# A chunked recurrence's triangular matrices, from 64 columns to 32, and one product with the block inverse

## The chip, the core and the metric

One core of a Trainium2 chip runs the whole program. The metric is device time in microseconds, the median of several executions. Engines: PE (matrix products), DVE (vector), ACT (scalar), POOL, SP (starts transfers). A matrix product of 32-bit floats is two passes on PE, and each pass is one weight load and one product: four instructions for one `pe.matmul` of the code.

## What is computed

Two layers follow each other on 256 tokens of width 1024: a mixture-of-experts block, and a block with an RWKV-7 recurrence beside block-sparse attention. The change is in the recurrence alone:

```python
def step(state, inp):
    r_t, w_t, k_t, v_t, a_t, b_t = inp
    sa = jnp.einsum('bhvk,bhk->bhv', state, a_t)
    state = (state * w_t[:, :, None, :] + sa[..., None] * b_t[:, :, None, :]
             + v_t[..., None] * k_t[:, :, None, :])
    return state, jnp.einsum('bhvk,bhk->bhv', state, r_t)
state0 = jnp.zeros((B, H, N, N), f32)          # B 1, H 8, N 64
_, y = lax.scan(step, state0, inputs)          # 256 steps
```

## The kernel before

The kernel does not run 256 steps. It cuts the tokens into two tiles of 128 (`tt` 0 and 1), each tile into four chunks of 32 (`CH`). Within a chunk, what the tokens do to one another is a strictly lower triangular 32x32 matrix M for each head, and the answer needs the inverse of I - M. M is cut into two diagonal blocks of 16 (`SUB`), called Mb, and the block off the diagonal, Mo. The diagonal part's inverse U is built from powers: P2 = Mb², P4, P8, and U = (I + Mb)(I + P2)(I + P4)(I + P8), with each power and each factor one round of products on PE and one of copies or sums on DVE and ACT. Then the right-hand side x0 is solved in three products: X1 = U x0, X2 = Mo X1, X = X1 + U X2.

The eight heads run as two batches `b` of four heads `m`. Tokens lie on partitions, so 128 partitions hold four chunks. The matrices are kept in blocks of 64 rows by 64 columns (two chunks, with zeros between them), two side by side on the partitions (`PAIRS`, `pair_rows`). So each matmul of the inverse is a 64x64 tile of PE's array with 64 moving columns, and a head takes two of them.

PE's order is written by hand, and PE works through it strictly. `tensor_steps` lists it for the semaphore counts; `scalar_steps` and `vector_steps` do the same for ACT and DVE. For one tile:

- `products` (m, lines 1163 to 1177): M and the r-by-b products, from the 64 key features. `key_products` (nk, 1179 to 1190): the same against k. Both for tile 0 stand ahead of the attention's product with v (L1205), except `key_products(0, 1)`, which writes the banks that attention used and so waits until ACT and DVE have emptied them (L1794, L2503).
- `squares_of` (p2, L1217 and L1221); p4 (L1244, L1248) with nv (L1255, the key matrix times v); p8 (L1266, L1269); du (L1279).
- x1 (L1289), x2 (L1298), x3 (L1307); then `rT_part` (L1320), `states` (L1336, L1340, L1344), `outputs` (L1353, L1357).
- A chain over the four chunks, one product for the next state (L1383) and one for the output (L1389), each waiting for DVE's `next_state` (L2566). In tile 0 the `products` of tile 1 are put between its links.

On DVE: `masks` (L2485, L2490, L2491) cut M into Mb, the transposed MA and MoT; the NK mask (L2508); U's updates (L2514, L2515, L2521); X = X1 + X3 (L2527); rT (L2532). In tile 1 `y_spread(0)` (L2445 to L2449, five steps that wait on each other) stands between U's last update and L2527. On ACT: the copies of P2, P4, P8 (L1817, L1818, L1825, L1835), x0 (L1829), X1 (L1841), X2 (L1845). On POOL: `powers_sum` (L2759), I + Mb transposed, behind the splits of weights (L2766). After the recurrence DVE normalizes the output (L2445 to L2473), then PE turns it (L1412) and the rest follows.

PE's program here is straight-line code, read from memory while it runs; there are loops in the expert stage and in the last stage.

Of the kernel before, what the change touches and what calls it, by code (L numbers as in the profile page):

```python
# [16 lines left out]
P = 128  # L17
# [64 lines left out]
CONSTS2 = [("sub_before", HD), ("subT_before", HD), ("chunkT_upto", HD), ("off_subT", HD), ("chunkT_before", HD), ("chunkT_upto2", HD),  # L82
           ("head_ones", P), ("head_col", 2), ("chunk_start", T), ("ident64", HD), ("inv_freq", ROT)]
# [24 lines left out]
def constants2():  # L108
# [4 lines left out]
    chunk, sub = own // CH == near // CH, own // SUB == near // SUB  # L113
# [3 lines left out]
        "sub_before": sub & (near < own), "subT_before": sub & (own < near), "chunkT_upto": chunk & (own <= near),  # L117
        "off_subT": chunk & ~sub & (own < near), "chunkT_before": chunk & (own < near), "chunkT_upto2": chunk & (own <= near),
        "head_ones": row // HD == col // HD, "head_col": row // HD == np.arange(2)[None, :],
        "chunk_start": np.tile(t % CH != 0, (P, 1)), "ident64": own == near,  # L120
# [5 lines left out]
def program(nc, A, out):  # L126
    ctx = ExitStack()
    with ctx:
# [216 lines left out]
        for b, a in enumerate((rt, ring[:, 2 * WBUF:4 * WBUF])):  # L345
            names = "Mb MA MoT NK P2 PU X1 X2".split()
            parts = [(4, HD), (4, 2, HD), (4, HD), (4, 2, HD), (4, HD), (4, 2, HD), (4, P), (4, P)]
# [125 lines left out]
        tensor_rest = ([("nk", 1), ("p4", 0), ("nv", 0), ("p4", 1), ("nv", 1)] + both_of("p8 du x1 x2 x3")  # L473
                       + [("rT", 0), ("fh", 0), ("rT", 1), ("fh", 1)])
        tensor_steps = [step for tt in range(TT) for step in tensor_head[tt] + [("p2", b) for b in FIRST_BATCH[tt]] + tensor_rest]
        scalar_rest = [("P4", 0), ("x0", 0), ("P4", 1), ("x0", 1)] + both_of("P8 X1 X2")
        vector_rest = both_of("NK U2 U4 U8 X3 rT")
# [215 lines left out]
        def _(pe):  # L693
# [468 lines left out]
            pair_rows = lambda c2: slice(c2 * HD, (c2 + 1) * HD)  # L1162

            def products(tt, b):

                B = quad(tt, b)
                for i2 in range(2):
                    for c2 in PAIRS:
                        i, rows, cols = 2 * b + i2, pair_rows(c2), slice(tt * P + c2 * HD, tt * P + (c2 + 1) * HD)
                        for half in range(2):  # L1170
                            k = slice(half * HD, (half + 1) * HD)
                            pe.matmul(B[2 + half][rows, i2 * HD:(i2 + 1) * HD], ar[k, i, 0, cols], b_hat[k, i, cols],
                                      start=i2 == 0, stop=True, skip_group_check=True)
                        for half in range(2):
                            k = slice(half * HD, (half + 1) * HD)
                            ins = pe.matmul(B[2 + half][rows, (1 + i2) * P:(2 + i2) * P].rearrange("p (w t) -> p w t", w=2),
                                            b_hat[k, i, cols], ar[k, i, :, cols], start=False, stop=True, skip_group_check=True)
                ins.then_inc(rec_done, 1)

            def key_products(tt, b):  # L1180

                B = quad(tt, b)
                for i2 in range(2):
                    for c2 in PAIRS:
                        i, rows, cols = 2 * b + i2, pair_rows(c2), slice(tt * P + c2 * HD, tt * P + (c2 + 1) * HD)
                        for half in range(2):
                            k = slice(half * HD, (half + 1) * HD)
                            ins = pe.matmul(B[half][rows, i2 * P:(i2 + 1) * P].rearrange("p (w t) -> p w t", w=2),
                                            k_hat[k, i, cols], ar[k, i, :, cols], start=i2 == 0, stop=True, skip_group_check=True)
# [19 lines left out]
            for tt in range(TT):  # L1209
                def squares_of(b):  # L1210
# [1648 lines left out]
```

## Time and profile before

| what | us |
|---|---|
| median of 3 runs | 1459.88 (1458.36 to 1462.13) |
| span of the profiled execution | 1457.0 |
| recurrence, first `products` to the last product of the chain | 1160.5 to 1218.7 |

The profiled execution has a span of 1457.0 us and is the only one with rows; its own device time is not listed apart from that span, and the median is 2.9 us above the span. The profile is read from its span: all times in rows are microseconds from its start. The recurrence is 58 us of it. Before it lie the expert layer and the projections, after it the output projections and the feed-forward layer.

### The profile page before, as it was taken

The page shows a single profiled execution, that of the slowest core. Times are in us where ns is not written, and L with a number is a line of the kernel's source. Part 1 is how long each engine was busy: PE and PEld are TensorE (multiplying, and loading weights), DVE is VectorE, ACT ScalarE, POOL GpSimd, SP SyncE. Part 2 cuts the span into 40 slices and gives each one's busy share as a digit, 9 for nine tenths or more (in the row PEclk, how much of TensorE's full clock was granted, in tenths as well). Part 3 has the DMA queues.
Part 4 walks back from the last instruction along what each step waited for, and adds up shares of the span by engine and source line. Part 5 has one row for each costly group of instructions (what it writes and reads, how often), then busy time and mean ns, then how long its engine had stood idle before and what let it go on. Part 6 is the DMA issues. An engine that isn't in the chain of part 4 may idle for free.

```text
span 1457.0 us, 23773 instructions
## 1 busy us (share of the span) xinstructions
PE 1388.7 (95%) x10233; PEld 792.7 (54%) x10233; DVE 551.3 (38%) x993; ACT 355.8 (24%) x517; POOL 92.4 (6%) x45
## 2 busy tenths in 40 slices
PE   9999999999999999899898998999999999999998
PEld 8653333333333333333333333333979998899997
DVE  5871211111111111111111111213989658777767
ACT  4630101100100010010000000102765543444452
POOL 0000000000000000000000000002000050132232
PEclk9999999999999999999999999999999999999999
DMA  9999999999999999999999999998544114255552
GB/s 374 366 388 413 430 431 431 424 435 432 427 426 434 430 432 425 436 432 431 430 425 432 429 428 434 432 427 367 183 145 145 70 51 161 87 201 188 184 191 86
DMA packets 35045, 491.38 MB, mean 337 GB/s; under 512 B 4144, under 2 KB 4656, under 8 KB 10320
## 3 DMA queue, kind: packets, MB, share of 16 engines
q1 hardware_dynamic: 34848, 490.47, 81.6%
q8 instruction: 42, 0.69, 0.2%
q10 hardware_dynamic: 144, 0.13, 0.0%
q14 instruction: 11, 0.09, 0.0%
HBM read 489.54 MB, written 1.05 MB: 337 GB/s over the span
## 4 chain that ended last, share of the span: by engine, by line
PE 71%; DMA 24%; DVE 2%; ACT 1%; issue 1%; SPq 0%; DVEq 0%
PE bank L957 20%; DMA ring<-in_w_exp 15%; PE bank L986 10%; PE bank L697 8%; DMA work<-in_w_exp 8%; PE bank L698 8%; PE bank L699 8%; PE bank L908 3%; PE bank L896 2%; PE bank L814 2%; ACT spare L1611 1%; PE bank L916 1%; PE bank L977 1%; DMA ring<-in_w_qkv 1%; PE bank L972 1%
## 5 line engine op out<-in xcount | busy, mean ns | idle before, releaser
L957 PE MATMUL bank<-ring,spare 128*64 128x512 f32 x1344 | 302.2, 602 | 22.2 <-DMA ring<-in_w_exp 22.0
L2168 DVE TENSOR_SCALAR work<-bank 128x512 f32<-128x512 f32 x32 | 22.1, 692 | 737.5 <-PE bank L957 737.5
L957 PEld LDWEIGHTS bank<-ring,spare 128*64 128x64 f32 x1344 | 97.3, 138 | 214.7 <-issue 182.1
L986 PE MATMUL bank<-ring,spare 128*64 128x512 f32 x672 | 148.8, 595 | 14.7 <-ACT spare L1611 14.7
L698 PE MATMUL bank<-work_parts,ring_parts 128*128 128x256 f32 x568 | 158.1, 278 | 0.0
L1607 ACT ACTIVATE work<-work 128x512 f32<-128x512 f32 x32 | 20.2, 631 | 531.9 <-DVE work L2168 531.9
L957 PE MATMUL bank<-work,spare 128*64 128x512 f32 x576 | 129.7, 600 | 5.8 <-DMA work<-in_w_exp 5.8
L698 PEld LDWEIGHTS bank<-work_parts,ring_parts 128*128 128x128 f32 x568 | 107.0, 188 | 1.1
L986 PEld LDWEIGHTS bank<-ring,spare 128*64 128x64 f32 x672 | 46.9, 137 | 103.1 <-issue 87.4
L697 PE MATMUL bank<-hn_hi,ring_parts 128*128 128x256 f32 x352 | 98.1, 279 | 0.0
L699 PE MATMUL bank<-hn_hi,ring_parts 128*128 128x256 f32 x352 | 96.5, 274 | 0.0
L957 PEld LDWEIGHTS bank<-work,spare 128*64 128x64 f32 x576 | 42.5, 137 | 87.5 <-issue 84.6
L1613 ACT COPY work<-bank 128x512 f32<-128x512 f32 x32 | 18.7, 585 | 231.4 <-PE bank L986 231.4
L908 PE MATMUL bank<-work 64*128 64x512 f32 x264 | 74.3, 641 | 0.7 <-ACT work L1613 0.7
L1871 ACT CAST ring_parts<-ring 128x2048 fp32r<-128x2048 f32 (+1 forms) x44 | 63.6, 1472 | 41.9 <-PE bank L699 41.9
L2785 POOL TENSOR_TENSOR ring_parts<-ring,ring_parts 128x1024 fp32r<-128x1024 f32 x22 | 56.9, 2585 | 190.0 <-ACT ring_parts L1871 190.0
L986 PE MATMUL bank<-work,spare 128*64 128x512 f32 x288 | 64.1, 594 | 4.7 <-ACT spare L1611 4.7
L697 PEld LDWEIGHTS bank<-hn_hi,ring_parts 128*128 128x128 f32 x352 | 65.8, 187 | 1.3 <-issue 0.2
L699 PEld LDWEIGHTS bank<-hn_hi,ring_parts 128*128 128x128 f32 x352 | 66.0, 188 | 0.0
L896 PEld LDWEIGHTS bank<-work 128*128 128x128 bf16 x1584 | 49.3, 97 | 26.7 <-issue 26.7
L2694 DVE TENSOR_TENSOR ring_parts<-ring,ring_parts 128x2048 fp32r<-128x2048 f32 x21 | 54.8, 2610 | 19.6 <-ACT ring_parts L1871 19.6
L2751 POOL CAST ring_parts<-spare 128x1536 fp32r<-128x1536 f32 x2 | 2.9, 1462 | 916.4 <-DMA spare<-in_w_lora 916.4
(493 smaller groups left out, 2092.6 us busy)
## 6 DMA issues: line engine op xcount, KB each, us to landing
ring<-in_w_exp SPq DMA_DIRECT2D x42, 4096.0 KB, 31.6
ring<-in_w_exp SPq DMA_DIRECT2D x42, 2048.0 KB, 26.3
work<-in_w_exp SPq DMA_DIRECT2D x14, 4096.0 KB, 33.1
work<-in_w_exp SPq DMA_DIRECT2D x26, 2048.0 KB, 28.5
spare<-in_w_exp SPq DMA_DIRECT2D x12, 2048.0 KB, 26.8
ring<-in_ffn_up SPq DMA_DIRECT2D x22, 1024.0 KB, 4.9
ring<-in_ffn_down SPq DMA_DIRECT2D x22, 512.0 KB, 3.5
ring<-in_w_out SPq DMA_DIRECT2D x4, 1024.0 KB, 25.4
```

The lines of the kernel that those rows point to most:

```text
L697: pe.matmul(to, left[0], right[0], start=start, stop=False, skip_group_check=True)
L698: pe.matmul(to, left[0], right[1], start=False, stop=False, skip_group_check=True)
L699: return pe.matmul(to, left[1], right[0], start=False, stop=stop, skip_group_check=True)
L814: ins = pe.matmul(bank[mix_bank[t][n]][:, :], mixT[:, k, t * P:(t + 1) * P], w_out[:, k, n * BANK:(n + 1) * BANK], start=k == 0, stop=k == ...
L896: ins = pe.matmul(x_bank[:, k * CAP:(k + 1) * CAP], h_part[:, part, t, k * P:(k + 1) * P], place[:, t, :], start=k == 0 and (t, part) == P ...
L908: ins = pe.matmul(bank[2 * t + n][:, :], place_T[lo:lo + CAP, t * P:(t + 1) * P], yy[lo:lo + CAP, :], start=False, stop=stop, skip_group_c ...
L957: ins = pe.matmul(to[n2 * CAP:(n2 + 1) * CAP, :], x_e[:, 4 * j + 2 * half + kk, :], w[:, b, kk, n2 * BANK:(n2 + 1) * BANK], start=False, s ...
L986: ins = pe.matmul(y_bank[n2 * CAP:(n2 + 1) * CAP, :], hidT[:, k % 4, k // 4 * CAP:(k // 4 + 1) * CAP], w[:, kk, n2 * BANK:(n2 + 1) * BANK] ...
L1871: act.copy(ff_hi[i][:, cols], ff_land[i][:, cols]).then_inc(ff_upper[i], 1)
L2168: dve.tensor_scalar(gt, bank[4][:, :], LIMIT, None, ALU.min).then_inc(gt_ready, 1)
L2694: dve.tensor_tensor(ff_rest[i][:, 0:2 * D], ff_land[i][:, 0:2 * D], ff_hi[i][:, 0:2 * D].bitcast(F32), ALU.subtract).then_inc(up_rest[i], 1)
L2785: pool.tensor_tensor(ff_rest[i][:, 2 * D:FF], ff_land[i][:, 2 * D:FF], ff_hi[i][:, 2 * D:FF].bitcast(F32), ALU.subtract).then_inc(down_res ...
```

## The change

M and its powers are kept as 32 rows by 32 columns, four chunks side by side on the partitions (`FOURS`, `chunk_rows`), without the zeros. Every product of the inverse becomes four 32x32 tiles of PE with 32 moving columns in place of two 64x64 tiles with 64. `products` and `key_products` make the 32-column parts with four matmuls for each head where there were two, and the r part, still 64 columns, with matmuls of its own. MoT is no longer made by a mask of the transposed matrix; Mo is cut from M itself.

The solve is turned round. After U a round tu makes U transposed (a product with a 32x32 identity) and T1 = Mo times U; ACT copies the first (Ud) and DVE the second (T1); a round w multiplies them, and DVE adds the result to U, which is then the whole inverse W = U + U Mo U. Then x1 multiplies W with x0. x2 and x3, the copy of X2 and the sum with X3 are gone, and rT waits for the copy of X1. x1's wait for x0 stays. nv runs as four tiles of 32 rows. The constants are narrower. Masks, copies and sums of DVE, ACT and POOL on these matrices go from 256 elements a partition to 128 (two masks of 256 to 192).

```diff
-        tensor_rest = (... + both_of("p8 du x1 x2 x3")
+        tensor_rest = (... + both_of("p8 du tu w x1")
-        scalar_rest = [...] + both_of("P8 X1 X2")
-        vector_rest = both_of("NK U2 U4 U8 X3 rT")
+        scalar_rest = [...] + both_of("P8 Ud X1")
+        vector_rest = both_of("NK U2 U4 U8 T1 W rT")
...
+            FOURS = range(P // CH)
+            chunk_rows = lambda c: slice(c * CH, (c + 1) * CH)
+            AT_MA = 2 * CH
+            WIDE = CH + HD
 
             def products(tt, b):
 
                 B = quad(tt, b)
                 for i2 in range(2):
+                    i = 2 * b + i2
+                    for w in range(2):
+                        to = slice(i2 * CH, (i2 + 1) * CH) if w == 0 else slice(AT_MA + i2 * WIDE, AT_MA + i2 * WIDE + CH)
+                        for c in FOURS:
+                            cols = slice(tt * P + c * CH, tt * P + (c + 1) * CH)
+                            for half in range(2):
+                                k = slice(half * HD, (half + 1) * HD)
+                                left, right = (ar[k, i, 0, cols], b_hat[k, i, cols])[::1 if w == 0 else -1]
+                                pe.matmul(B[2 + half][chunk_rows(c), to], left, right, start=i2 == 0 and w == 0, stop=True, skip_group_check=True)
+                for i2 in range(2):
+                    i, at = 2 * b + i2, AT_MA + i2 * WIDE + CH
                     for c2 in PAIRS:
-                        i, rows, cols = 2 * b + i2, pair_rows(c2), slice(tt * P + c2 * HD, tt * P + (c2 + 1) * HD)
+                        cols = slice(tt * P + c2 * HD, tt * P + (c2 + 1) * HD)
                         for half in range(2):
                             k = slice(half * HD, (half + 1) * HD)
-                            pe.matmul(B[2 + half][rows, i2 * HD:(i2 + 1) * HD], ar[k, i, 0, cols], b_hat[k, i, cols],
-                                      start=i2 == 0, stop=True, skip_group_check=True)
+                            ins = pe.matmul(B[2 + half][pair_rows(c2), at:at + HD], b_hat[k, i, cols], ar[k, i, 1, cols],
+                                            start=False, stop=True, skip_group_check=True)
+                ins.then_inc(rec_done, 1)
...
                     for m in range(4):
-                        for c2 in PAIRS:
-                            rows = pair_rows(c2)
-                            pe.matmul(B[2][rows, m * HD:(m + 1) * HD], Z["MA"][rows, m, 0, :], Z["Mb"][rows, m, :],
+                        for c in FOURS:
+                            rows = chunk_rows(c)
+                            pe.matmul(B[2][rows, m * CH:(m + 1) * CH], Z["MA"][rows, m, 0:CH], Z["Mb"][rows, m, :],
                                       start=m == 0, stop=True, skip_group_check=True)
...
                     pe.wait_ge(rec_ready, count(vector_steps, "U8", tt, b))
-                    pe.wait_ge(rec_copied, count(scalar_steps, "x0", tt, b))
                     for m in range(4):
-                        for c2 in PAIRS:
-                            rows = pair_rows(c2)
-                            ins = pe.matmul(B[1][rows, m * P:(m + 1) * P], Z["PU"][rows, m, 1, :], x0[rows, tt, head(b, m)[0], :],
+                        cols = slice(m * CH, (m + 1) * CH)
+                        for c in FOURS:
+                            rows = chunk_rows(c)
+                            pe.matmul(B[2][rows, cols], Z["PU"][rows, m, 1, :], const2("ident32")[rows, :], start=m == 0, stop=True, skip_group_check=True)
+                        for c in FOURS:
+                            rows = chunk_rows(c)
+                            ins = pe.matmul(B[0][rows, cols], Z["Mo"][rows, m, :], Z["PU"][rows, m, 1, :],
                                             start=m == 0, stop=True, skip_group_check=True)
                     ins.then_inc(rec_done, 1)
                 for b in range(2):
                     B, Z = quad(tt, b), batch[b]
-                    pe.wait_ge(rec_copied, count(scalar_steps, "X1", tt, b))
+                    pe.wait_ge(rec_copied, count(scalar_steps, "Ud", tt, b))
+                    pe.wait_ge(rec_ready, count(vector_steps, "T1", tt, b))
                     for m in range(4):
-                        for c2 in PAIRS:
-                            rows = pair_rows(c2)
-                            ins = pe.matmul(B[2][rows, m * P:(m + 1) * P], Z["MoT"][rows, m, :], Z["X1"][rows, m, :],
+                        for c in FOURS:
+                            rows = chunk_rows(c)
+                            ins = pe.matmul(B[3][rows, m * CH:(m + 1) * CH], Z["Ud"][rows, m, :], Z["T1"][rows, m, :],
                                             start=m == 0, stop=True, skip_group_check=True)
                     ins.then_inc(rec_done, 1)
                 for b in range(2):
                     B, Z = quad(tt, b), batch[b]
-                    pe.wait_ge(rec_copied, count(scalar_steps, "X2", tt, b))
+                    pe.wait_ge(rec_ready, count(vector_steps, "W", tt, b))
+                    pe.wait_ge(rec_copied, count(scalar_steps, "x0", tt, b))
                     for m in range(4):
-                        for c2 in PAIRS:
-                            rows = pair_rows(c2)
-                            ins = pe.matmul(B[0][rows, m * P:(m + 1) * P], Z["PU"][rows, m, 1, :], Z["X2"][rows, m, :],
+                        for c in FOURS:
+                            rows = chunk_rows(c)
+                            ins = pe.matmul(B[1][rows, m * P:(m + 1) * P], Z["PU"][rows, m, 1, :], x0[rows, tt, head(b, m)[0], :],
                                             start=m == 0, stop=True, skip_group_check=True)
                     ins.then_inc(rec_done, 1)
 
                 def rT_part(b):
...
-                    pe.wait_ge(rec_ready, count(vector_steps, "X3", tt, b))
+                    pe.wait_ge(rec_copied, count(scalar_steps, "X1", tt, b))
...
                 if tt > 0:
                     y_spread(0)
                 for b in range(2):
                     B, Z = quad(tt, b), batch[b]
-                    dve.wait_ge(rec_done, count(tensor_steps, "x3", tt, b))
-                    dve.tensor_tensor(Z["X1"], Z["X1"], B[0][:, :].rearrange("p (m t) -> p m t", m=4), ALU.add).then_inc(rec_ready, 1)
+                    dve.wait_ge(rec_done, count(tensor_steps, "tu", tt, b))
+                    dve.tensor_copy(Z["T1"], near(B[0][:, 0:P])).then_inc(rec_ready, 1)
+                for b in range(2):
+                    B, Z = quad(tt, b), batch[b]
+                    dve.wait_ge(rec_done, count(tensor_steps, "w", tt, b))
+                    dve.wait_ge(rec_ready, count(vector_steps, "U8", tt, b))
+                    dve.tensor_tensor(Z["PU"][:, :, 1, :], Z["PU"][:, :, 1, :], near(B[3][:, 0:P]), ALU.add).then_inc(rec_ready, 1)
```

`key_products`, p4, nv, p8 and du are rewritten as `products` and `squares_of` are: `for c in FOURS` and 32 columns in place of `for c2 in PAIRS` and 64. `states`, `outputs` and the chain are as before.

## Rows read from the trace of the kernel before

**Rows 1.** The page, part 1: busy us, share of the span, instructions of each engine
```profile
PE 1388.7 (95%) x10233; PEld 792.7 (54%) x10233; DVE 551.3 (38%) x993; ACT 355.8 (24%) x517; POOL 92.4 (6%) x45
```

**Rows 2.** Table by stretch, the recurrence: us, busy (instructions) of each engine, clock, DMA
```profile
1165.40:1180.20 14.80, 14.57 (x370) 14.07 (x368) 5.92 (x13) 10.73 (x23) 10.33 (x5) 1.00 0.34 122
1180.20:1191.70 11.50, 10.87 (x436) 9.99 (x432) 8.30 (x25) 2.77 (x3) 3.53 (x2) 1.00 0.02 5
1191.70:1207.35 15.65, 15.12 (x388) 14.47 (x384) 9.60 (x25) 7.64 (x19) 6.25 (x5) 1.00 0.02 3
1207.35:1218.70 11.35, 10.09 (x356) 8.93 (x352) 9.70 (x23) 0.58 (x2) 0.00 (x0) 1.00 0.02 4
```

**Rows 3.** Timeline of PE, lines 1266 and 1269 (p8): start us, us, what
```profile
1172.13 0.33 PE L1266 MATMUL bank<-ring 64*64 64x64 f32 x4
1172.25 0.33 PE L1269 MATMUL bank<-ring 64*64 64x64 f32 x4
```

**Rows 4.** Timeline of PE about its two longest halts without a semaphore
```profile
1184.67 0.28 PE L1353 MATMUL bank<-ring 64*64 64x64 f32 x2
1185.57 0.27 PE L1353 MATMUL bank<-ring 64*64 64x64 f32 x1 [0.63 <-issue]
...
1211.07 0.22 PE L1340 MATMUL bank<-ring,work 32*64 32x64 f32 x1
1211.70 0.28 PE L1340 MATMUL bank<-ring,work 32*64 32x64 f32 x3 [0.41 <-issue]
```

**Rows 5.** Table by stretch again, from about a halt's block start, and between halts
```profile
1182.11:1184.80 2.69, 2.69 (x131) 2.56 (x130) 1.35 (x4) 0.86 (x1) 0.00 (x0) 1.00 0.02 6
...
1185.50:1211.20 25.70, 25.10 (x763) 23.78 (x764) 17.28 (x48) 8.22 (x20) 9.78 (x6) 1.00 0.02 4
```

**Rows 6.** DMA: instruction queue, 1165 to 1218 us; GB/s, 0.1 us slices from 1182, 1186, 1208
```profile
q8 instruction: 13, 0.21, 1.8%
...
GB/s 0 0 0 0 0 0 0 0 0 0 0 0 164 0 0 0 0 0 0 0 0 0 0 0 0 0 0 0 0 0 0 0 0 0 0 0 0 0 0 0
...
GB/s 0 0 0 0 0 0 164 0 0 0 0 0 0 0 0 0 0 0 0 0 0 0 0 0 0 0 0 0 0 0 0 0 0 0 0 0 0 0 0 0
...
GB/s 0 0 0 0 0 0 0 0 0 164 0 0 0 0 0 0 0 0 0 0 0 0 0 0 0 0 0 0 0 0 0 0 0 0 0 0 0 0 0 0
```

**Rows 7.** Groups by line, 1160 to 1219 us: x1, copy of X2, sum with X3, mask
```profile
L1289 PE MATMUL bank<-work,ring 64*64 64x128 f32 x64 | 3.9, 268 | 0.0
...
L1845 ACT COPY ring<-bank 128x512 f32<-128x512 f32 x4 | 2.3, 586 | 1.2 <-PE bank L1298 1.2
...
L2527 DVE TENSOR_TENSOR ring<-ring,bank 128x512 f32<-128x512 f32 x4 | 2.7, 687 | 5.4 <-PE bank L1307 5.4
...
L2491 DVE TENSOR_TENSOR ring<-bank,work 128x128 f32<-128x128 f32 x8 | 2.2, 281 | 0.0
```

**Rows 8.** Timeline: attention's eviction and `nk` of batch 1
```profile
1166.77 0.68 DVE L2503 TENSOR_TENSOR work_parts<-bank,work_parts 128x512 fp32r<-128x512 f32 x1
...
1167.59 0.67 PE L1188 MATMUL bank<-work 64*64 64x128 f32 x16
```

**Rows 9.** Timeline of DVE: first and last of five steps of `y_spread(0)`
```profile
1202.55 0.68 DVE L2445 TENSOR_REDUCE work<-ring 128x8 f32<-128x512 f32 x1
...
1204.93 0.69 DVE L2449 TENSOR_REDUCE work<-ring 128x8 f32<-128x512 f32 x1
```

**Rows 10.** Chain that ended last, in order of time: start, us, what
```profile
1209.69 0.50 DVE ring L2532 x2
...
1226.89 0.70 DVE ring L2473
```

**Rows 11.** Table by stretch about two pauses of PE in the expert loop
```profile
599.00:602.70 3.70, 1.42 (x8) 0.57 (x8) 0.00 (x0) 0.33 (x1) 0.00 (x0) 0.99 1.01 434
602.70:606.00 3.30, 3.30 (x10) 1.22 (x8) 0.00 (x0) 0.00 (x0) 0.00 (x0) 0.50 1.06 457
...
698.00:701.00 3.00, 0.91 (x5) 0.34 (x6) 0.00 (x0) 0.00 (x0) 0.00 (x0) 1.00 0.96 415
```

More of the change, by code:

```diff
@@ L112, in constants2 @@
     own, near = row % HD, np.arange(HD)[None, :]
-    chunk, sub = own // CH == near // CH, own // SUB == near // SUB
+    chunk = own // CH == near // CH
+    in_chunk, beside = row % CH, np.arange(CH)[None, :]
+    sub = in_chunk // SUB == beside // SUB
     t = np.arange(T)
@@ L1352, in outputs @@
                             rows = pair_rows(c2)
-                            pe.matmul(quad(tt, 0)[m // 2][rows, i * HD:(i + 1) * HD], batch[b]["MA"][rows, m, 1, :], batch[b]["X1"][rows, m, HD:P],
+                            pe.matmul(quad(tt, 0)[m // 2][rows, i * HD:(i + 1) * HD], batch[b]["MA"][rows, m, CH:], batch[b]["X1"][rows, m, HD:P],
                                       start=b == 0 and m % 2 == 0, stop=False, skip_group_check=True)
@@ L1356, in outputs @@
                             rows = pair_rows(c2)
-                            ins = pe.matmul(quad(tt, 0)[m // 2][rows, i * HD:(i + 1) * HD], batch[b]["NK"][rows, m, 1, :],
+                            ins = pe.matmul(quad(tt, 0)[m // 2][rows, i * HD:(i + 1) * HD], batch[b]["NK"][rows, m, CH:],
                                             vn[rows, tt, hh * HD:(hh + 1) * HD], start=False, stop=False, skip_group_check=True)
@@ L1834, in _ @@
                     act.wait_ge(rec_done, count(tensor_steps, "p8", tt, b))
-                    act.copy(Z["P2"], four(B[2][:, 0:T])).then_inc(rec_copied, 1)
+                    act.copy(Z["P2"], four(B[2][:, 0:P])).then_inc(rec_copied, 1)
                 if tt == 0:
@@ L1839, in _ @@
                     B, Z = quad(tt, b), batch[b]
+                    act.wait_ge(rec_done, count(tensor_steps, "tu", tt, b))
+                    act.copy(Z["Ud"], four(B[2][:, 0:P])).then_inc(rec_copied, 1)
+                for b in range(2):
+                    B, Z = quad(tt, b), batch[b]
                     act.wait_ge(rec_done, count(tensor_steps, "x1", tt, b))
                     act.copy(Z["X1"], four(B[1])).then_inc(rec_copied, 1)
-                for b in range(2):
-                    B, Z = quad(tt, b), batch[b]
-                    act.wait_ge(rec_done, count(tensor_steps, "x2", tt, b))
-                    act.copy(Z["X2"], four(B[2])).then_inc(rec_copied, 1)
                 if tt == 0:
@@ L2506, in _ @@
                     for half in range(2):
-                        src, hd = two(B[half][:, 0:T]), slice(2 * half, 2 * half + 2)
-                        ins = dve.tensor_tensor(Z["NK"][:, hd], src, over(NK_mask, 2), ALU.mult)
+                        ins = dve.tensor_tensor(Z["NK"][:, 2 * half:2 * half + 2], heads_of(B[half][:, 0:T - HD]), over(NK_mask, 2), ALU.mult)
                     ins.then_inc(rec_ready, 1)
@@ L2520, in _ @@
                         dve.wait_ge(rec_ready, count(vector_steps, before, tt, b))
-                        dve.tensor_tensor(Z["PU"][:, :, 1, :], Z["PU"][:, :, 1, :], four(B[which][:, 0:T]), ALU.add).then_inc(rec_ready, 1)
+                        dve.tensor_tensor(Z["PU"][:, :, 1, :], Z["PU"][:, :, 1, :], near(B[which][:, 0:P]), ALU.add).then_inc(rec_ready, 1)
                 if tt > 0:
```

113 lines of the change are left out of this document (60 added, 53 removed).

## The prediction

> **What bounds the kernel now.** I read the table by stretch first, then PE's timeline, then the transfers of the instruction queue. PE is busy 95% of the span [rows 1], so the question is what PE does in the 58 us of the recurrence. There the clock is 1.00 of 2.4 GHz and DVE, ACT and POOL are idle for a good part [rows 2]; the order is a strict ping-pong of two batches on PE. The time of a round can be read from p8: four instructions (two matmuls, two passes each, on the two 64x64 tiles) start every 0.117 us (1172.13 to 1172.25) [rows 3]. With their weight loads that is eight instructions in 0.117 us, or 14.6 ns each.
>
> The second thing the reader should see is two halts of PE that no semaphore explains. In the middle of `outputs` PE stops at 1184.67 and goes on at 1185.57; in the middle of `states` it stops at 1211.07 and goes on at 1211.70; both are put down to "issue" [rows 4]. Between the two restarts PE records 763 products and 764 loads, 1527 in all [rows 5]. With the nine waits that stand alone in PE's code there, that is 1536, six times 256. The instruction queue moved 13 pieces, 0.21 MB, in 53 us [rows 6]: 16 KB each. PE is fed in blocks of 256 instructions, and both halts are at the start of a block. The transfer before the first halt began at 1183.2; the next ones began at 1186.6 and 1208.9 [rows 6]. Each took about 1.17 us (1.8% of 16 engines in 53 us, over 13). So the transfer begun at 1183.2 ended near 1184.3 and PE went on some 1.3 us later; the one begun at 1208.9 ended near 1210.1 and PE went on 1.6 us later. After the restart at 1185.57 the next transfer began 1.1 us on. I read this as: only one block is fetched ahead, the fetch begins when PE's queue enters the block before it, and the new block is usable about 1.1 + 1.17 + 1.45 = 3.7 us later. The block that ended in the first halt had begun at 1182.11 (261 instructions to the halt, a few still in flight from before [rows 5]), so block to block took 3.46 us there. That one had PE's queue running ahead at its start; a block entered after a halt has not. **P, the least time for 256 PE instructions, lies between 3.3 and 4.1 us; I take 3.6**, between the direct 3.46 and the sum 3.7.
>
> The Trainium skill, page "Runtime: NRT & Kernel Launch", section "Instruction fetch mechanics", says the same of the parts: two lines of 16 KiB, 256 instructions, and a queue of the sequencer's own that fetches the next line while one runs. It calls the cost of crossing a line mostly hidden. The two halts agree with the parts and not with the hiding; by the hiding the sum would be that of the first rival.
>
> **The change part by part.** *Instructions.* One matmul is four PE instructions. Per tile of 128 tokens, the matmuls before and after: `products` 32 and 80, `key_products` 16 and 48, squares 32 and 64, p4 32 and 64, nv 16 and 32, p8 32 and 64, du 16 and 32, tu 0 and 64, w 0 and 32, x1 16 and 32, x2 and x3 32 and 0. That is 224 and 512, so 288 more; in two tiles 576 matmuls, 2304 instructions, nine blocks.
>
> *From the first `products` (1160.5) to the first rT of tile 1 (1207.4).* Before, 46.9 us and 2625 instructions, 10.3 blocks: 4.6 us a block, above P, so the fetch shows only in places. After, 4929. Counting back from 1185.57 in steps of 256, some 190 instructions of the block under way remain at 1160.5 and the next block is already there; these 190 are `products` and take 0.9 us. From 1161.4 on, 4739 instructions are 18.5 blocks. Block 19 begins 18 P later: 1161.4 + 64.8 = 1226.2. The half block in it is x1 and then the wait for the copy of X1: one batch of x1 (a quarter of 3.9 us, so 0.9 to 1.0, with twice the instructions in the same time as two tiles become four) [rows 7], 0.27 for its last pass to end, 0.59 for the copy (that of X2 is alike) [rows 7]: 1.9 us. rT begins at 1228.1, 20.7 us later than now.
>
> Does anything else set those blocks? A block of 256 instructions of 32x32 work is 16 groups of four matmuls. Between 0.063 us a group (a pass of 32 columns taking half of 53 ns and the same 5 ns on top, worked out from 0.117 for two passes [rows 3]) and 0.117 (no gain), it is 1.0 to 1.9 us of work. A hop from PE's last pass over a copy and back is about 0.6 us (0.22 for the pass, 0.28 for a 128-element operation as the mask L2491 [rows 7], 0.1 to return), and a block has one or two that the other batch does not cover. All that is under 3.6. The removed sum with X3 (0.69) and copy of X2 (0.59) [rows 7] and the halved DVE operations therefore buy nothing. `key_products(0, 1)` still waits for the attention's eviction (DVE till 1167.45, PE at 1167.59) [rows 8], which falls inside a fetch wait. In tile 1 the copies T1 now queue on DVE behind the five steps of `y_spread(0)`, 1202.55 to 1205.6, 3.06 us [rows 9]; w, and PE behind it, wait for them. The round tu is 256 instructions, a whole block, so the fetch covers that wait; without that cover it would cost 2.8.
>
> *After that rT.* The instructions are the same. The chain runs through DVE from 1209.69 to 1227.6 [rows 10], so a block late by part of a P costs little: I take 0.5. What comes after the recurrence moves as it is; w_out's transfer waits for the recurrence's output and moves too. Narrower constants are nothing. Changes of tile shape, about five more per tile, fall into fetch waits.
>
> *Sum.* 1457.0 + 20.7 + 0.5 = 1478.2 for the span; the median lies 2.9 above the span now, so 1481. With P at 3.3 the 18 blocks give 15.3 in place of 20.7 (1475.7), at 4.1 29.7 (1490).
>
> **The rivals.** *The fetch hides (faster).* If more blocks are fetched ahead than I read, or the wait is not paid at every block, PE runs at 0.063 a group. A batch then needs about 4.1 us of PE from squares to x1 where it needs 6.8 (squares, p4, p8 and du halve; x2 and x3, 0.9 each, go; tu and w come with 0.75). Walking both batches with a hop of 0.6 after each round, rT comes 3.8 us earlier in tile 0 and 1.8 in tile 1, where `y_spread(0)` stands in the way [rows 9]; `products` give back 0.1. 1457.0 - 5.5 + 2.9 = 1454.4. For it: only two clear halts. Against it: 1527 recorded instructions between them, and their place behind a transfer. The sign turns where P is under about 2.5: 46.9 less 0.9, over 18.5 blocks.
>
> *Small tiles do not pay, and the fetch hides (same).* If a pass of 32 columns costs what one of 64 does, a group of four keeps 0.117 us; tile 0 gains 1.3 from x2 and x3, tile 1 loses 0.2: 1457.0 - 1.1 + 2.9 = 1458.8. The trace of before has no 32-column pass, so it cannot rule this out. The Trainium skill, page "TensorEngine Tiling (Array Packing)", section "Instruction Overhead", speaks for it: about 60 cycles for each matmul, so that one short column run is as long as 60, and a warning not to take the tiling from a side that is small already. No run here shows it yet.
>
> *The fetch binds and the clock falls (slower still).* In the expert loop PE worked 1.42 of 3.7 us, and the 3.3 us after that ran at 0.50, which is 1.2 GHz; after 0.91 of 3.0 us it did not fall [rows 11]. Fetch waits would leave PE idle about half the time. At 1.2 GHz the 32x32 work still fits in P; x1, `states` and `outputs`, at 14 ns an instruction now, do not: about 5 us more, 1486.
>
> *The fetch binds more weakly*, with P near 2.9: 1468.
>
> **How the numbers follow.** Fetch bound at full clock 0.64; with the clock falling 0.13; weaker 0.05; hidden and faster 0.11; hidden and same 0.07. About 0.3% (4.4 us) is what a measurement of this kernel can tell from no change. So slower 0.82, same 0.07, faster 0.11. The range takes in P from 3.3 to 4.1, the fallen clock and the weaker binding, and leaves out the two cases in which the fetch hides: 1468 to 1492. The predicted time is the likeliest case's, 1481.
>
> **What would show it.** PE's products go from 10233 to 11385, and the instruction queue moves some nine pieces more. In the recurrence PE should halt for 1.5 to 2.5 us about every 3.6 us, put down to "issue", and blocks of 256 should stand 3.5 to 3.8 us apart; the groups of p8 should take 0.06 us between halts (0.12: the second rival). The stretch to the first rT of tile 1 should take 67 us in place of 46.9. If PE runs through 512 instructions in less than 5 us without a halt, my reading of the fetch is wrong, and with it the sign.

## The result and the profile after

The changed kernel takes 1490.8 us (median of 4 runs, 1486.8 to 1496.2) against 1460.6 us on the same chip: 1.021 times as long, 95% interval 1.019 to 1.0229. That is 30.2 us more; 21 were forecast. Of the four runs two lie below the upper end of the forecast range (1492) and two above it, the nearer of these by 0.1 us.

The profiled execution has a span of 1494.4 us and is the longest of the four. The page, part 1 (busy us, share, instructions), and part 4 (engines on the chain that ended last):

```profile
PE 1397.3 (93%) x11385; PEld 800.6 (54%) x11385; DVE 546.4 (37%) x997; ACT 352.9 (24%) x517; POOL 91.3 (6%) x45
...
PE 70%; DMA 24%; DVE 2%; issue 2%; ACT 1%; SPq 0%; DVEq 0%
```

1152 products more than in [rows 1] are the 576 matmuls of two passes. PE's busy time rose by 8.6 us only, so the other 29 us of the longer span are time in which PE stood still. Where, is seen in PE's timeline of the recurrence: start us, us, what, and in brackets the idle time before it and what ended it. All halts put down to "issue" that are longer than 1 us:

```profile
1168.72 3.57 PE L1227 MATMUL bank<-ring,work 128*64 128x128 f32 x34 [2.80 <-issue]
1179.07 0.26 PE L1270 MATMUL bank<-ring 32*32 32x32 f32 x2 [3.30 <-issue]
1186.10 0.26 PE L1291 MATMUL bank<-ring 32*32 32x32 f32 x2 [1.90 <-issue]
1190.18 0.27 PE L1314 MATMUL bank<-ring 32*32 32x32 f32 x3 [1.82 <-issue]
1194.01 0.48 PE L1324 MATMUL bank<-ring 32*32 32x32 f32 x19 [1.57 <-issue]
...
1210.33 0.68 PE L1182 MATMUL bank<-work 64*32 64x32 f32 x56 [1.55 <-issue]
1214.34 0.27 PE L1202 MATMUL bank<-work 64*32 64x32 f32 x8 [1.63 <-issue]
1218.08 0.31 PE L1243 MATMUL bank<-ring 32*32 32x32 f32 x6 [2.04 <-issue]
1221.99 0.33 PE L1270 MATMUL bank<-ring 32*32 32x32 f32 x8 [1.02 <-issue]
...
1229.98 0.21 PE L1288 MATMUL bank<-ring 32*32 32x32 f32 x1 [1.95 <-issue]
1234.09 0.26 PE L1311 MATMUL bank<-work,ring 32*32 32x32 f32 x2 [1.88 <-issue]
1237.80 0.37 PE L1324 MATMUL bank<-ring 32*32 32x32 f32 x11 [1.43 <-issue]
```

Before, the two longest were of 0.63 and 0.41 us [rows 4]. Now there are thirteen of 0.9 us or more, they fall in whatever round happens to be running, and the restarts stand 3.7 to 4.1 us apart: 1186.10, 1190.18, 1194.01; 1210.33, 1214.34, 1218.08, 1221.99. Counted in PE's records, with the waits that stand alone between them, each restart is 256 instructions, or a multiple of 256, after the one before (within one or two). The instruction queue moved 19 pieces in the 80 us from the first `products` (1162.00) to the first rT of tile 1 (1241.56):

```profile
q8 instruction: 19, 0.31, 1.7%
```

The same stretch by parts: up to the start of the first full block of 256, three blocks, fifteen blocks, from the last restart to rT, and the chain after it (us, busy us (instructions) of PE, PEld, DVE, ACT, POOL, then clock, DMA share, GB/s; an instruction that reaches over a boundary counts on both sides):

```profile
1162.00:1163.15 1.15, 1.15 (x93) 1.04 (x98) 0.52 (x1) 1.04 (x2) 0.00 (x0) 1.00 0.98 413
1163.15:1179.07 15.92, 8.98 (x397) 8.05 (x398) 4.73 (x18) 3.66 (x9) 4.79 (x4) 0.88 0.55 212
1179.07:1237.80 58.73, 39.24 (x1912) 35.13 (x1912) 18.60 (x61) 12.33 (x33) 15.68 (x10) 0.67 0.02 4
1237.80:1241.56 3.76, 3.76 (x76) 3.38 (x75) 0.29 (x1) 0.58 (x1) 0.00 (x0) 0.50 0.02 4
1241.56:1253.50 11.94, 10.58 (x355) 9.46 (x352) 9.01 (x22) 2.17 (x3) 0.00 (x0) 0.92 0.02 4
```

Fifteen blocks in 58.73 us are 3.9 us each. The first three are slower, 5.3 us each, with the DMA engines half busy. And the clock, 1.00 throughout before [rows 2], is down to its lower level of 1.2 GHz for long stretches (the first row is the 3.4 us before it fell: PE worked 1.68 of them):

```profile
1181.95:1185.36 3.41, 1.68 (x136) 1.40 (x127) 0.70 (x3) 0.89 (x4) 1.19 (x1) 1.00 0.02 5
1185.36:1199.01 13.65, 9.40 (x372) 8.42 (x375) 2.37 (x9) 3.31 (x7) 2.34 (x1) 0.50 0.01 4
1199.01:1216.08 17.07, 12.83 (x658) 11.34 (x653) 8.63 (x30) 4.38 (x8) 8.88 (x6) 1.00 0.02 5
1216.08:1243.39 27.31, 18.04 (x767) 16.20 (x772) 7.12 (x21) 5.26 (x16) 0.46 (x1) 0.50 0.02 4
```

So it is the prediction's third rival that holds: the fetch binds and the clock falls. The experiments size the two.

### The profile page after: what moved, and what is told of

It reads as the page before. It is cut to its first block, busy times and chain, and to the rows that moved or that the text cites. A ratio compares the mean times of both kernels' runs of the same rounds, so it can differ in the third digit from the quotient of the medians.

```text
span 1494.4 us, 26089 instructions
## 1 busy us (share of the span) xinstructions
PE 1397.3 (93%) x11385; PEld 800.6 (54%) x11385; DVE 546.4 (37%) x997; ACT 352.9 (24%) x517; POOL 91.3 (6%) x45
## 4 chain that ended last, share of the span: by engine, by line
PE 70%; DMA 24%; DVE 2%; issue 2%; ACT 1%; SPq 0%; DVEq 0%
PE bank L959 19%; DMA ring<-in_w_exp 18%; PE bank L988 10%; PE bank L699 8%; PE bank L700 8%; PE bank L701 8%; DMA work<-in_w_exp 5%; PE bank L910 3%; PE bank L898 2%; PE bank L816 2%; ACT spare L1638 1%; PE bank L918 1%; PE bank L979 1%; PE bank L974 1%; DMA ring<-in_w_qkv 0%
## 5 line engine op out<-in xcount | busy, mean ns | idle before, releaser
L700 PE MATMUL bank<-work_parts,ring_parts 128*128 128x256 f32 x568 | 159.4, 281 | 0.0
L699 PE MATMUL bank<-hn_hi,ring_parts 128*128 128x256 f32 x352 | 99.4, 282 | 0.0
L701 PE MATMUL bank<-hn_hi,ring_parts 128*128 128x256 f32 x352 | 99.1, 282 | 0.0
L699 PE MATMUL bank<-work_parts,ring_parts 128*128 128x256 f32 x216 | 60.5, 280 | 0.0
```

What stands on the lines that cost most here:

```text
L699: pe.matmul(to, left[0], right[0], start=start, stop=False, skip_group_check=True)
L700: pe.matmul(to, left[0], right[1], start=False, stop=False, skip_group_check=True)
L701: return pe.matmul(to, left[1], right[0], start=False, stop=stop, skip_group_check=True)
```

## The experiments

The kernel before was measured beside each kernel on the same chip; the last column is the difference of the two medians. The ratio, with its interval, is not the quotient of these two medians, so the two columns can differ by about 1 us.

| kernel | us (median) | ratio to before, 95% | us over before |
|---|---|---|---|
| the change | 1490.8 | 1.021 (1.019 to 1.0229) | +30.2 |
| half_chunks | 1474.0 | 1.0081 (1.0067 to 1.0096) | +13.0 |
| cols32_old_solve | 1485.1 | 1.0161 (1.0146 to 1.0176) | +24.1 |
| block64 | 1464.9 | 1.0025 (1.0015 to 1.0035) | +3.9 |
| block64_late_spread | 1461.6 | 0.9997 (0.9987 to 1.0007) | +0.6 |
| late_spread | 1491.2 | 1.0204 (1.018 to 1.0227) | +31.4 |
| probe_quiet | 1481.3 | 1.0143 (1.0123 to 1.0163) | +21.5 |
| probe_half_block | 1461.6 | 1.0014 (1.0003 to 1.0025) | +2.2 |
| probe_loop | 1477.7 | 1.0111 (1.009 to 1.0132) | +16.2 |
| probe_weights | 1488.2 | one run | +28.4 |
| later_weights | 1487.6 | 1.0188 (1.0172 to 1.0203) | +28.2 |
| kept_busy | 1490.6 | 1.0198 (1.0174 to 1.0222) | +30.8 |
| kept_busy_to_tu | 1489.0 | 1.0207 (1.0192 to 1.0223) | +29.7 |

### The fetch by itself: probe_quiet and probe_loop

In the kernel before, ahead of the first rT of tile 0, where the DMA engines are idle:

```diff
+                if tt == 0:
+                    for n in range(384):
+                        at = slice(n % 4 * CH, (n % 4 + 1) * CH)
+                        pe.matmul(quad(0, 1)[3][at, 0:1], const2("ident64")[at, 0:CH], const2("ident64")[at, 0:1], ...)
                 rT_part(0)
```

> The kernel before with 384 matmuls of 32x32 on one column added in a row on PE, between the last solve and the first rT of the first tile of 128 tokens, when no weights are being loaded. They write one column of a bank that nobody reads; results are the same. 1536 instructions of PE, 6 blocks of 256, with next to no work. Theory (each block of 256 takes at least about 3.9 us to fetch, whatever is in it): 6 x 3.9 = 23, about 1483 (1479 to 1487), and in the trace PE runs each block in 1 to 2 us and then halts for 2 to 3. Rival (more blocks are fetched ahead, or the instructions themselves set it): evenly spaced instructions without halts; at 4 ns each (a group of four 32-column matmuls in 0.063 us) +6 us, 1467.

It cost 21.5 us. PE's timeline of the probe, and the table of the stretch between the first and the last restart shown (an earlier halt, at 1180.74, is of 0.56 us):

```profile
1184.48 1.88 PE L1364 MATMUL bank<-work 32*32 32x1 f32 x128 [2.19 <-issue]
1187.94 1.88 PE L1364 MATMUL bank<-work 32*32 32x1 f32 x128 [1.58 <-issue]
1191.41 1.88 PE L1364 MATMUL bank<-work 32*32 32x1 f32 x128 [1.58 <-issue]
1195.14 1.88 PE L1364 MATMUL bank<-work 32*32 32x1 f32 x128 [1.85 <-issue]
1198.88 0.49 PE L1364 MATMUL bank<-work 32*32 32x1 f32 x22 [1.86 <-issue]
```

```profile
1184.48:1198.88 14.40, 7.53 (x512) 7.19 (x513) 0.00 (x0) 0.00 (x0) 0.00 (x0) 0.50 0.02 5
```

No engine but PE works, no semaphore is waited for, and after each 128 products (256 instructions with their loads) PE stops. Four blocks in 14.40 us: 3.60 each, from 3.46 to 3.74. The clock is at 1.2 GHz all the while; the intervals are set by the fetch, not by PE's work of 1.88 us a block. Not all of the 21.5 us lies there: from rT's first product to the chain's first took 6.4 us before and takes 8.4 here, with the clock still at 0.50 until 1202.

The second kernel has the same 384 matmuls as 24 turns of a loop over 16:

```diff
+                    with pe.Fori(0, 24):
+                        for n in range(16):
```

> The same 384 one-column matmuls in the same quiet place as the straight run of 1536 instructions, but as a loop of 24 turns over 16 matmuls (64 instructions). Theory (what costs is new code, not the number of instructions executed): the loop is fetched once, so the cost is the instructions' own 1.7 us for 256 at the low clock, as in the straight run between its halts, 10 us, with the branches perhaps 12, against 21.5 in the straight run: 1470 to 1473. Rival 1 (the number of instructions executed counts, wherever they come from): 21 again, 1481. Rival 2 (every turn of the loop fetches its block anew): 24 x 3.6 = 86 us, 1546.

The table of the loop, and the DMA queues in it:

```profile
1181.59:1193.96 12.37, 11.50 (x770) 10.47 (x768) 0.69 (x1) 2.71 (x3) 0.00 (x0) 0.72 0.00 0
```

```profile
DMA packets 0, 0.00 MB, mean 0 GB/s; under 512 B 0, under 2 KB 0, under 8 KB 0
```

The 1536 instructions ran in 12.4 us without one transfer, where the straight line took its blocks at 3.6 us. So new code is what costs, and both rivals fall. They fall by the trace and not by the time, which lies between the theory's 1470 to 1473 and the first rival's 1481. The forecast was missed on the high side: a turn took 0.51 us, so the loop 12.4 and not 10. Another 1.2 us lie between rT's first product and the chain's first (7.7 in place of 6.4), where the clock is at 0.50 for the first 2 us. The remaining 2.6 were not taken apart.

### Less code in the change: half_chunks

```diff
-                        for c in FOURS:
+                        for c in FOURS[:2]:
... in p2, p4, p8, du, tu, w; x1 takes const2("ident32") for c >= 2
```

> The changed kernel, but in the rounds p2, p4, p8, du, tu and w only the first two of the four chunks of each head are multiplied, and x1 takes the unit matrix for the other two: the inverses of half of the chunks are left out. Waits, copies, sums and the order stay. 320 matmuls fewer, 1280 instructions of PE, 5 blocks of 256. Theory (the fetch of PE's instructions sets the time, about 3.9 us for each block): 5 x 3.9 = 19.5 us less than the changed kernel's 1490.8, about 1471 (1467 to 1477), with the halts still about 3.9 us apart but fewer. Rival 1 (the added rounds with their copies and sums set the time, whatever the number of matmuls): no change, 1488 to 1493. Rival 2 (PE's work on small tiles sets it; a group of two tiles takes as long as one of four): no change either, and no long halts.

+13.0 in place of +30.2: 17.2 us for 5 blocks, 3.4 each, inside the expected range though 3.9 a block had been put down. All waits, copies and sums stayed, and a group of four tiles became one of two. The rivals that put the loss down to rounds or to PE's work on small tiles forecast no difference and fall.

### The two halves of the change: cols32_old_solve, block64, block64_late_spread

The first keeps the 32-column tiles and puts x1, x2, x3 back; the second keeps 64x64 tiles and takes the new solve.

> The 32-column tiles alone: four 32x32 tiles in every round as in the changed kernel, but the old solve x1, x2, x3 in place of tu, w, x1. 480 matmuls a tile of 128 tokens against 512 in the changed kernel and 224 in the kernel before: 1 block of 256 instructions less than the changed kernel in all, 8 more than before. Theory (fetch): 1490.8 - 4, and up to 3 more for the hops x1 to x2 to x3 where no halt covers them: 1487 (1483 to 1493), halts every 3.9 us. Rival (the block inverse with its rounds tu and w is what costs): at the time before or under it, 1455 to 1463.

> The block inverse alone: tu, w, x1 in place of x1, x2, x3, everything in 64x64 tiles as before. 240 matmuls a tile of 128 tokens against 224: 128 instructions of PE more in all, half a block. Theory (fetch): 10.8 blocks in some 46 us stay above 3.9 us a block, so the fetch hardly binds; what is saved is two rounds of 128 columns and the larger copy and sum, less tu and w: 1 to 2 us in the first tile; in the second the copies T1 now wait behind y_spread(0) on DVE, which takes the gain back: 1459 (1456 to 1462). Rival (the new solve costs by its own rounds): 1475 or more. Rival 2 (fetch already binds everywhere in the kernel before): +2, 1462.5.

> The block inverse alone in 64x64 tiles, with y_spread(0) moved on DVE from ahead of T1 to behind the sums W. Theory: where the fetch doesn't bind, y_spread(0) (3.06 us on DVE) stands in the way of T1, w and x1, so moving it gives 1.5 to 2.8 us against the block inverse with y_spread(0) in its old place: 1457 (1454 to 1460). Rival (it lies beside other work in this order too): no difference between the two, within 1 us.

The small tiles alone, 8 blocks more code than before, bring 24.1 of the 30.2 us, 3.0 a block. Against the change one block less brought 6.1 where 4 were forecast; the other 2 were not separated. The new solve alone costs 3.9 where a gain of 1.6 was forecast (1459), outside the expected range. PE's timeline of block64 and DVE's, in tile 1, show the greater part of it:

```profile
1208.18 1.36 PE L1302 MATMUL bank<-ring 64*64 64x64 f32 x32 [2.04 <-DVE ring L2531]
```

```profile
1204.64 0.68 DVE L2450 TENSOR_REDUCE work<-ring 128x8 f32<-128x512 f32 x1
...
1207.02 0.69 DVE L2454 TENSOR_REDUCE work<-ring 128x8 f32<-128x512 f32 x1
1207.62 0.75 DVE L2531 COPY ring<-bank 128x256 f32<-128x256 f32 x2
```

The copy T1 (L2531) stands behind `y_spread(0)` (L2450 to L2454), and w (L1302) waits 2.04 us for it. After that wait the clock falls, and x1, which follows w, runs at 1.2 GHz (table by stretch of block64):

```profile
1209.40:1212.40 3.00, 3.00 (x32) 3.00 (x31) 0.42 (x1) 0.59 (x1) 0.00 (x0) 0.51 0.02 5
```

From x1's first product to rT's it takes 3.0 us here and 1.8 in block64_late_spread: the wait and the clock together are 3.3. With `y_spread(0)` moved behind W the time falls by 3.3 us as well, to the time before within 0.1%. That is more than the 1.5 to 2.8 expected, and still above the expected range of 1454 to 1460. What is left is the half block of added code. In PE's timeline of block64_late_spread two halts stand in the first tile, one of them inside w:

```profile
1179.88 0.85 PE L1302 MATMUL bank<-ring 64*64 64x64 f32 x22 [0.47 <-issue]
...
1187.64 0.27 PE L1349 MATMUL bank<-work 32*64 32x64 f32 x1 [1.12 <-issue]
```

That was the error in the expectation for block64: 4.3 us a block on the average left no room at the places where the instructions are dense. In the second tile, where no halt falls into it, the new solve takes 6.2 us from du's first product to rT's in place of 6.7, so it saves 0.5 a tile and not 1 to 2; in the first tile the halt inside w takes that back, and from rT to the chain it is 7.3 us in place of 6.4.

### Is the edge that near? probe_half_block

probe_quiet with 32 matmuls in place of 384.

> The kernel before with 32 one-column matmuls (128 instructions, half a block) in the same quiet place as the long run of 384. Theory (the kernel before already runs at the edge of its fetch from there on, so that half a block more costs most of its 1.8 us): +1.3 to 2, 1462.3. Rival (the recurrence of the kernel before has room in its fetch, 4.5 us a block against 3.6, so only the instructions' own time shows): +0.5 to 0.9, 1461.2.

+2.2 us (0.4 to 3.7 by the interval). The theory's 1.3 to 2 lies in it, and so does the rival's 0.5 to 0.9: not told apart by the times. In its trace the recurrence, from the first `products` to the end of the chain, is 2.3 us longer than before (60.5 against 58.2), of which 0.65 lie at the added matmuls themselves. That leans to the theory, but it is one execution.

### y_spread(0) in the change: late_spread

```diff
-                if tt > 0:
-                    y_spread(0)
                 for b in range(2):  # T1
...
                 for b in range(2):  # W
...
+                if tt > 0:
+                    y_spread(0)
```

> The changed kernel with y_spread(0) moved on DVE from ahead of T1 to behind the sums W. Theory (the halt in tu covers y_spread(0)): no difference from the changed kernel, 1490.8 within 2 us. Rival (the copies T1 that queue behind it hold PE): 2 to 3 us less, 1488.

No gain. DVE's timeline of the changed kernel shows why: `y_spread(0)` and the first copy T1 end at 1234.99, during tu, whose second half had been waiting for its instructions until 1234.09:

```profile
1231.73 0.68 DVE L2472 TENSOR_REDUCE work<-ring 128x8 f32<-128x512 f32 x1
...
1234.10 0.69 DVE L2476 TENSOR_REDUCE work<-ring 128x8 f32<-128x512 f32 x1
1234.71 0.28 DVE L2553 COPY ring<-bank 128x128 f32<-128x128 f32 x1
```

Beside block64 this is a pair: the same five steps cost 3.3 us, 2.0 of them as a wait, where the fetch doesn't cover them, and nothing that can be measured where it does.

### The slow first blocks: probe_weights and later_weights

The first puts probe_quiet's 384 matmuls ahead of `products(0, 0)`, the second issues the second half of branch_a's weights later:

```diff
             sp.wait_ge(attn_done, 3)
+            sp.wait_ge(rec_done, count(tensor_steps, "x1", 0, 0))
             sp.dma_start(ring[:, BA_AT[0] * D:...], A["w2_branch_a"][:, 2 * D:4 * D])
```

> The same 384 matmuls of one column (6 blocks of 256 instructions) ahead of the first products instead, while the weights of branch_b (2 MB) and half of branch_a (1 MB) are being loaded. Theory 1 (the instruction block is moved by the same DMA engines and comes late while they are full): blocks take 4.5 to 6 us while the transfers run, as the two longest blocks of the changed kernel did (5.6 and 6.1 us), and 3.9 after. Rival (those two were long for another reason, such as the wait for the attention's eviction): 3.9 us throughout.

> The changed kernel with the second half of branch_a's weights (1 MB) issued after x1 of the first tile of 128 tokens instead of after the attention. Theory (a fetch that falls into a bulk transfer comes late): the block that took 6.05 us (to the restart at 1179.07 in the changed kernel's trace, while those weights were under way) falls to 3.7 to 4.3, and one of the blocks after the first tile's x1 (between 1196 and 1206) lengthens to 5 or more in its place; the time of the whole stays within 2 us of 1490.8. Rival (that block was long because of the wait for the attention's eviction ahead of it): it stays at 6.

PE's timeline of probe_weights, then that of later_weights:

```profile
1168.72 1.88 PE L1195 MATMUL bank<-work 32*32 32x1 f32 x128 [4.86 <-issue]
1172.46 1.88 PE L1195 MATMUL bank<-work 32*32 32x1 f32 x128 [1.85 <-issue]
```

```profile
1174.14 0.21 PE L1271 MATMUL bank<-ring 32*32 32x32 f32 x2 [0.76 <-issue]
1177.44 0.47 PE L1278 MATMUL bank<-work,ring 32*32 32x64 f32 x18 [1.55 <-issue]
...
1197.83 0.27 PE L1368 MATMUL bank<-ring,work 32*64 32x64 f32 x2 [1.91 <-issue]
```

In the probe the block fetched while weights land (until about 1168) took 6.1 us, the next ones, with the same instructions, 3.5 to 4.0. In later_weights the halt of 3.30 us before p4 shrank to 0.76 (block 3.1 us in place of 6.05), and a halt of 1.91 appeared in `states` where the weights now land; the block there took 4.6 us, less than the 5 forecast. So a fetch under a bulk transfer comes late. The records of the instruction queue say the same: in the changed kernel the transfers for which PE waits at the end of the two slow blocks begin 3.1 and 3.8 us after those blocks are entered, all others before the first rT of tile 1 0.8 to 1.7. The median is 3.2 us under 1490.8, more than the 2 expected, but over the kernel before on its own chip the time fell by 2 us, which the intervals don't separate from nothing.

### The clock: kept_busy and kept_busy_to_tu

```diff
+                def keep_busy(n):
+                    for r in range(2):
+                        pe.matmul(quad(tt, b)[n][:, :].rearrange(...), yb_parts[0][:, 2 * r, 0:P], yb_parts[0][:, 2 * r:2 * r + 2, :], start=False, ...)
... called after nv, p8, du, tu (and, in the first kernel, w)
```

> The changed kernel with extra work for PE that needs few instructions: after each of nv, p8, du, tu and w of each batch two matmuls of 128x128 on 512 columns into a PSUM bank that nobody reads at that time, 40 in all, some 80 instructions (0.3 block, about +1.2 us by the fetch), about 0.9 us of work each time. Results are the same. They fill the halts, so that the granted clock should stay at 1.00. Theory (fetch sets the time, the fallen clock adds only where PE's own work is on the path: x1 of both tiles, 1.5 us each, little else): 1.2 - 3 against 1490.8, so 1489 (1485 to 1493). Rival (the fallen clock is the cause of most of the loss over the 1481 that was predicted, or of the loss altogether): 1475 to 1482.

> The changed kernel with the extra work for PE (two matmuls of 128x128 on 512 columns each time) only after nv, p8, du and tu, not after w, where it stood in front of x1. 32 matmuls, 64 instructions, a quarter of a block. Theory (the fallen clock costs x1 1.5 us in each tile and little else): x1 of a tile takes 2 us in place of 3.4, the time falls by about 2, to 1488.5 (1486 to 1491). Rival (the clock doesn't matter, since the fetch covers all): no difference, 1490.8 within 1. Rival 2 (the clock is most of what the forecast of 1481 lacked): 1483.

The clock came back where the work was added: in kept_busy_to_tu it is 1.00 in the solve of both tiles (first fence, table by stretch). Elsewhere it still falls: from the first `products` to the first rT of tile 1 its mean is 0.86, against 0.71 in the changed kernel. A product of x1 took 266 ns there (second fence, the view of x1's line, min/median/max) in place of 416 in the changed kernel (third fence):

```profile
1182.00:1199.00 17.00, 14.30 (x616) 10.51 (x606) 3.16 (x13) 6.21 (x12) 2.36 (x1) 1.00 0.02 5
1224.00:1243.00 19.00, 16.58 (x701) 13.10 (x702) 9.32 (x24) 3.82 (x8) 0.00 (x0) 1.00 0.02 4
```

```profile
L1343 PE MATMUL bank<-work,ring x128: 265/266/292, 1193.8 to 1235.2; 32*32 32x128 f32 x128
```

```profile
L1334 PE MATMUL bank<-work,ring x128: 388/416/417, 1194.3 to 1241.2; 32*32 32x128 f32 x128
```

The time did not move by what can be measured: +30.8 and +29.7 against +30.2. The rival in which the clock is most of what the forecast lacked (1475 to 1483) falls. Between a gain of some 3 us and none the runs don't decide, since the added work has its own price and the clock came back only in part. Nor do the traces: the recurrence took 91.7 us in the changed kernel, 88.7 and 87.9 in these two, but 89.5 in late_spread, which adds no work.

## Why the prediction was right

The time lies in the range, on the side and by the cause that were forecast; the size was 9.8 us short (1490.8 against 1481). The case that came true is not the likeliest one, at full clock, but the one given 0.13, with the clock down. That the range still held the time is in part luck: its width was meant for P, and 4.4 us came from transfers that the prediction had not thought of. By its steps:

- *Blocks of 256 instructions, one fetched ahead, no hiding.* Right, and now shown without the change: probe_quiet. The Trainium skill, page "Runtime: NRT & Kernel Launch", section "Instruction fetch mechanics", has the blocks and the queue of the sequencer's own. "Mostly hidden" is not what the runs show: 21.5 us for six blocks of next to no work, some 2 of them behind the blocks, while the clock was down. The first rival fell with it.
- *2304 instructions more.* 1152 products more, as counted, and nine pieces more from the instruction queue: 19 against 10 in the same part of the kernel before.
- *P, 3.6 us.* Right for blocks with next to no work: 3.60 on the average in the probe (single ones are shorter, as 3.40 from 1182.70 to 1186.10 in the changed kernel). As the mean of the recurrence it was low, the first term of the sum that was mis-sized. The 18 blocks from 1163.15 to 1237.80 took 74.65 us and not 64.8. Of these 9.9 us, 4.4 are the two blocks under the weights' transfers (5.58 and 6.05), which the prediction had left out: its table showed a DMA share of 0.34 there [rows 2], and it never asked who shares those engines. 1.5 are the block that holds x1 of tile 0 at 1.2 GHz (5.12), and 3.9 are the fifteen others, at 3.86. The stretch from the first `products` to the first rT of tile 1, foretold at 67, took 79.6. Why a block takes 3.86 in the recurrence and 3.60 in the probe is open. In the records of the instruction queue a transfer begins 1.1 us after a restart in the probe, and 1.0 to 1.7 us after it in the change, 1.36 on the average from 1179.07 on. The transfers themselves take the same 1.1 us in both. So the later start is as large as the difference of 0.26; what holds it back there was not found.
- *x1 and the copy, 1.9 us.* 3.76, from 1237.80 to 1241.56: 0.2 are the end of w, which the block still held, and x1 ran at 1.2 GHz. The clock's fall had been given 0.13 and a price of 5 us. It happened, and most of these 1.9 and of the 1.5 above, some 3 us, are its price by the trace, which the runs with added work could neither confirm nor exclude.
- *Small tiles pay if they are fed.* A group of four, two passes each, started every 0.06 us at full clock, as worked out (0.063); three groups of p2 in PE's timeline:

```profile
1172.31 0.24 PE L1243 MATMUL bank<-ring 32*32 32x32 f32 x8
1172.37 0.24 PE L1239 MATMUL bank<-ring 32*32 32x32 f32 x8
1172.43 0.24 PE L1243 MATMUL bank<-ring 32*32 32x32 f32 x8
```

  Half of the 0.117 of [rows 3], so the second rival falls by its mechanism too. The Trainium skill, page "TensorEngine Tiling (Array Packing)", section "Instruction Overhead", says that a matmul of one column takes as long as one of 60; four tiles of 32 columns with two passes in some 63 ns do not bear that out for the rate.
- *The fetch covers `y_spread(0)`; uncovered it costs 2.8.* The first by late_spread, the second by block64: 3.3. The size is near, but 1.3 of it are x1 at the lower clock, which the 2.8 had not held.
- *0.5 us after rT.* The chain took 0.7 longer than before. Another 2.5 us of the profiled span lie in a last stretch that is longer or shorter whatever the kernel is (below).

From the forecast span of 1478.2 to 1494.4, then: 9.9 for the blocks, 1.9 for x1, 1.8 for the first block's later start (the first `products` came 1.5 us later in this execution), 0.2 for the chain, and 2.5 of the last stretch. The median lies 5.4 us below this execution's time, so not all of that is the change's.

## What to carry to other kernels

Count PE's instructions, not only its columns: here smaller tiles halved the time of a product and doubled the code, and where straight-line code comes denser than 256 instructions in 3.6 us it is the code that sets the time. Look for halts without a semaphore at equal numbers of instructions in the kernel before; if they are there, added instructions cost most of their price (3.0 to 3.4 us a block here) and removed work gained nothing that could be measured. A loop short enough to stay in place ran without a fetch in probe_loop, and a large transfer kept out of such a stretch took the slow block away; whether either would win time in the changed kernel is not shown. And a wait can cost more than its length: after 2.04 us of it in block64 the clock fell, and x1 took 1.3 more.

## What the runs showed that I had not expected

A loop of 64 instructions ran 24 turns without a transfer of code. The Trainium skill, page "Runtime: NRT & Kernel Launch", section "Instruction fetch mechanics", prefers unrolled code because a branch out of the two blocks at hand must wait for a fetch; this loop's branch stays within them, and here unrolling was what cost (21.5 against 16.2 us).

A 16 KB fetch can wait behind bulk transfers for some 2 us: 6.1 us a block against 3.5 to 4.0.

The last stretch of the program runs at one of two paces whatever the kernel is. Tables by stretch from the end of the recurrence's chain, of the changed kernel and of the one before:

```profile
1253.50:1494.40 240.90, 235.59 (x1643) 218.45 (x1638) 174.31 (x273) 102.23 (x112) 56.70 (x22) 1.00 0.49 166
```

```profile
1218.60:1457.00 238.40, 233.06 (x1644) 215.20 (x1638) 174.59 (x273) 102.12 (x112) 56.88 (x22) 1.00 0.48 167
```

The same products take 1% longer, and the difference grows steadily over most of the stretch. Of the other profiled executions half_chunks, block64_late_spread, late_spread, later_weights, probe_weights and probe_loop had the longer one, the remaining six the shorter. So 2.5 us of a single profile's span need have nothing to do with the change.
